# Eight low parts of the first expert table's weights made by GpSimd instead of VectorE

**Profile.** The page is one execution under the profiler, slowest core; times in us unless marked ns, Lnnn a source line. Parts: engine busy times, 40 slices in busy tenths (PEclk is TensorE's granted clock), DMA queues, the critical chain, the costliest instruction groups (busy, mean ns, idle before and its releaser), DMA issues.

```text
span 2502.2 us, 35461 instructions
## 1 busy us (share of the span) xinstructions
PE 2463.0 (98%) x13593; PEld 2236.5 (89%) x13593; DVE 1800.2 (72%) x3332; ACT 1167.5 (47%) x1970; POOL 541.9 (22%) x344
## 2 busy tenths in 40 slices
PE   8999999999999999999999999999999999999998
PEld 7788888999999999999999999788788888888887
DVE  7876678998998886799888987777786335533323
ACT  6555466467767786333333335444422223422222
POOL 3222165133222342365544400000000000000000
PEclk9999999999999999999999999999999999999999
DMA  4211345588888999999999972222374223233231
GB/s 169 69 61 43 118 144 173 188 313 317 323 297 296 343 395 336 390 389 390 390 393 391 389 272 75 84 97 84 131 266 163 96 91 108 76 101 101 97 98 42
DMA packets 191239, 519.15 MB, mean 207 GB/s; under 512 B 15896, under 2 KB 67096, under 8 KB 187872
## 3 DMA queue, kind: packets, MB, share of 16 engines
q1 hardware_dynamic: 154208, 382.66, 43.1%
q0 software_dynamic: 36864, 134.23, 14.5%
HBM read 464.34 MB, written 52.49 MB: 207 GB/s over the span
## 4 chain that ended last, share of the span: by engine, by line
PE 92%; DVE 5%; ACT 1%; issue 1%; DMA 0%; POOL 0%; DVEq 0%; SPq 0%; ACTq 0%
PE P L1266 28%; PE P L1268 28%; PE P L1267 28%; PE P L1611 2%; PE P L1273 1%; DVE wl L1723 1%; DVE D L1723 1%; ACT wh L2370 0%; PE P L1544 0%; PE P L1543 0%; PE P L1542 0%; PE P L1522 0%; PE P L1521 0%; PE P L1524 0%; PE P L1520 0%
## 5 line engine op out<-in xcount | busy, mean ns | idle before, releaser
L1266 PE MATMUL P<-XH,wh 128*128 128x512 f32 (+2 forms) x2272 | 847.2, 373 | 7.5 <-DVE wl L1723 5.3
L1268 PE MATMUL P<-XH,wl 128*128 128x512 f32 (+2 forms) x2272 | 824.8, 363 | 0.0
L1267 PE MATMUL P<-XL,wh 128*128 128x512 f32 (+2 forms) x2272 | 823.9, 363 | 0.0
L2370 ACT ACTIVATE wh<-raw 128x1024 fp32r<-128x1024 f32 x458 | 482.4, 1056 | 347.5 <-PE P L1268 339.9
L1723 DVE TENSOR_TENSOR wl<-raw,wh 128x1024 fp32r<-128x1024 f32 x418 | 507.6, 1222 | 74.1 <-ACT wh L2370 73.9
L1266 PEld LDWEIGHTS P<-XH,wh 128*128 128x128 f32 x2272 | 428.8, 189 | 53.3 <-DVE wl L1723 7.8
L1268 PEld LDWEIGHTS P<-XH,wl 128*128 128x128 f32 x2272 | 427.6, 188 | 47.5
L1267 PEld LDWEIGHTS P<-XL,wh 128*128 128x128 f32 x2272 | 428.7, 189 | 42.5 <-issue 1.9
L1266 PE MATMUL P<-AH,wh 128*128 128x384 f32 x1024 | 343.4, 335 | 1.7 <-DVE wl L1723 1.7
L1268 PE MATMUL P<-AH,wl 128*128 128x384 f32 x1024 | 342.6, 335 | 0.0
L1267 PE MATMUL P<-AL,wh 128*128 128x384 f32 x1024 | 342.6, 335 | 0.0
(11 more groups left out here) (329 smaller groups left out, 3284.8 us busy)
## 6 DMA issues: line engine op xcount, KB each, us to landing
raw<-wts SPq DMA_DIRECT2D x211, 512.0 KB, 3.6
raw<-ut SPq DMA_DIRECT2D x128, 512.0 KB, 6.6
raw<-vt SPq DMA_DIRECT2D x128, 512.0 KB, 12.1
hdram<-HID SPq DMA_DIRECT2D x64, 384.0 KB, 4.7
gdram<-GS SPq DMA_DIRECT2D x24, 1024.0 KB, 6.4
GI<-gdram SPq DMA_DIRECT2D x16, 1536.0 KB, 16.5
HI<-hdram SPq DMA_DIRECT2D x32, 768.0 KB, 16.7
AWC<-adat SPq DMA_DIRECT2D x64, 256.0 KB, 5.0
```

What stands on the lines that cost most here:

```text
L1266: e.matmul(bank, wh[:, w], H, start=start, stop=False)
L1267: e.matmul(bank, wh[:, w], L, start=False, stop=False)
L1268: return e.matmul(bank, wl[:, w], H, start=False, stop=stop)
L2370: return e.activation(dst, src, ACT.Copy)
```

**Timings so far.**

| | before |
|---|---|
| median of 3 runs | 2504.7 us (2503.89 to 2505.29) |
| span of the profiled execution | 2502.2 us |
| TensorE (PE) busy | 2463.0 us, 98% |
| TensorE weight load (PEld) busy | 2236.5 us, 89% |
| VectorE (DVE) busy | 1800.2 us, 72% |
| ScalarE (ACT) busy | 1167.5 us, 47% |
| GpSimd (POOL) busy | 541.9 us, 22% |
| granted TensorE clock, share of full | 0.996 |
| chain of work that ended last | PE 92%, DVE 5%, ACT 1%, issue 1% |

**Reference program.**

```python
q = (xc @ wq).reshape(PEER_CHUNK, PEER_HEADS, 2, PEER_HALF)
s = jnp.einsum('chpd,hpkd->chpk', q, subkeys).astype(jnp.float32)
s1, i1 = lax.top_k(s[:, :, 0], PEER_TOPK)
s2, i2 = lax.top_k(s[:, :, 1], PEER_TOPK)
...
cs, ci = lax.top_k(cand, PEER_TOPK)
eidx = jnp.take_along_axis(cidx, ci, axis=-1)
g = jax.nn.softmax(cs, axis=-1)
ug = jnp.take(u_table, eidx, axis=0)
vg = jnp.take(v_table, eidx, axis=0)
hid = jnp.einsum('cd,chkd->chk', xc, ug).astype(jnp.float32)
a = jax.nn.gelu(hid, approximate=False) * g
return jnp.einsum('chk,chkd->cd', a.astype(vg.dtype), vg)
```

**Patch.** The low part of eight more units, with numbers 57, 59, ... 71, is made by GpSimd. The first table's units are 49 (`U_U`) to 176, so these are its ninth, eleventh, ... 23rd. Which engine makes a unit's low part is asked by the two engines' `low`, by the load that reuses the unit's `raw` buffer, and by TensorE's wait ahead of the unit; the counts that they wait for follow from the same function.

```diff
 def low_on_pool(i):
-    return 5 <= i < U_WQ or U_WQ + 4 <= i < U_U
+    return 5 <= i < U_WQ or U_WQ + 4 <= i < U_U or U_U + 8 <= i < U_U + 24 and i % 2 == 1
```

**Predicted.** TensorE was taken to bound nearly the whole program, starving for VectorE's low parts only between about 460 and 500 us. Of 4.1 us of stalls 3 us would go: 2504.7 - 3 = 2501.7 us, range 2498.8 to 2505.0 us.

**Effect.** About level: a run takes 0.24% more time than it did.

| | before | after |
|---|---|---|
| median, 12 runs each, taken side by side | 2503.65 us (2502.67 to 2506.05) | 2511.14 us (2507.61 to 2512.42) |
| ratio of the times, with its 95% interval | 1 | 1.0024 (1.0016 to 1.0032) |
| the profiled execution's own time | | 2508.01 us |
| span of the profiled execution | 2502.2 us | 2506.2 us |
| VectorE busy | 1800.2 us | 1803.4 us |

The changed kernel is slower. The twelve times fall into two groups, five from 2507.6 to 2509.1 us and seven from 2511.1 to 2512.4 us; the profiled execution belongs to the lower one, so its trace explains the 4.0 us between the two spans and not the whole 7.5 us between the medians.

What follows compares the result with a forecast made beforehand.

Steps and rivals of the forecast that it cites:

- starves between 460 and 500 us: First table's stage: TensorE waits five times for `wl` while VectorE is busy 18.7 to 19.0 of every 20 us.
- the 4.1 us of stalls counted: TensorE's five waits for `wl`, 460 to 500 us; 24 missing matmuls at 0.171 us each make the same 4.1 us.
- GpSimd's longer subtraction is covered: First table's stage: a low part taking 1.2 us longer is asked for up to three units, some 12 us, ahead.
- But the relief won't be whole: ... so perhaps half is left: First table's stage: 6.1 us of relief before the last wait, perhaps halved by VectorE and GpSimd hindering each other.
- the 3 us that were to be gained: First table's stage: 3 us of TensorE's 4.1 us of stalls were expected to go.
- The forecast's own way to a slower kernel: Each GpSimd subtraction stretches two VectorE operations by 0.755 us, 1.51 against 1.219 us saved; 2507 us; slower by over 0.2%: 0.06.
- its 2.3 us of further delay: In the slower case, VectorE falls 2.3 us further behind through stretched operations in the first table's stage.
- gathers that queue behind low parts: In the slower case, gathers now queue behind low parts on GpSimd; with VectorE's delay it ends at 2507 us.

**Why the prediction was wrong.**

The change took 2511.14 us against 2503.65 us before, slower by 0.24% (interval 0.16% to 0.32%), where 2501.7 us and no change beyond 0.2% were forecast; the time lies outside the range given.

The main cause: while GpSimd subtracts, an instruction of VectorE with two operands that begins later waits for GpSimd's end. VectorE lost 11.9 us in this way for the 9.8 us that it was relieved of, and TensorE, which waits for VectorE in this stage, waited longer.

**What held.** TensorE bounds the first table's stage and starves between 460 and 500 us for low parts that VectorE makes: with VectorE relieved and nothing on GpSimd that reads, eight zero-fills in place of the subtractions, the kernel took 2499.08 us against 2504.67 us, and these waits were gone. The relief was worth even more (5.6 us) than the 4.1 us of stalls counted; a wait of 0.7 us for the indices, which the forecast had not counted, went with them. The estimate that GpSimd's longer subtraction is covered held too: in this stage no wait of TensorE was for a low part made by GpSimd.

**The step that failed** is "But the relief won't be whole: ... so perhaps half is left", from which came the 3 us that were to be gained; in their place 7.5 us were lost. It took the cost of the two engines hindering each other from one low part on VectorE that had taken 1.974 us in place of 1.219, some 0.75 us or so for each subtraction given away. But the hindrance is no drag, it is a full wait. Six instructions grew by 11.9 us together, five of them by some 2 us each (1.22 to 3.42 us for one), against 9.8 us saved, so VectorE ended 2.1 us behind where it should have been 9.8 us ahead. The one low part of 1.974 us was such a wait too, of which only the end was met. In the timelines of before, GpSimd runs an instruction with two inputs beside it:

```profile
425.50 1.29 POOL L2782 TENSOR_TENSOR AWB<-AWB,CBB 128x512 f32<-128x512 f32 x1 [4.57 <-DMA AWB<-adat]
425.90 1.97 DVE L1723 TENSOR_TENSOR wl<-raw,wh 128x1024 fp32r<-128x1024 f32 x1
```

VectorE's instruction ends 1.08 us after GpSimd's, as the one of 3.42 us does: so a subtraction of GpSimd's, 2.4 us long, could cost far more than 0.75 us. The forecast's own way to a slower kernel, two instructions stretched by 0.755 us per subtraction, gave 1.51 us per subtraction, and the profile gave 11.9 / 8 = 1.49. That its 2.3 us of further delay came so near to the 2.1 us was luck: not two instructions per subtraction were stretched, but one, by 1.3 to 2.2 us, at six of the eight. Its other part, gathers that queue behind low parts, was there (the first gather began at 489.92 us in place of 463.21), but with the fills a delay of 20 us cost nothing. The forecast gave a chance of 0.06 to slower by over 0.2%.

That this is the cause is shown by the fills, beside which the same two-operand instructions took 1.22 us, and by two kernels that moved only four low parts to GpSimd. Four made while VectorE ran its top-16 instructions, whose rows show a single input shape: 2500.77 us against 2504.67, faster. Four made a few units later, beside the two-operand index work: 2509.63 us, slower, with instructions of 3.42, 3.30 and 3.55 us in place of 1.22, 1.23 and 1.48.

**What was missed besides.** Two subtractions were saved ahead of the first wait for a low part (2.4 us) and two instructions stretched there (4.3 us), so the stretching came first and the relief later: the short waits joined into one of 2.83 us, and TensorE then ran at half its clock from 464.8 to 468.2 us, which cost 1.6 us. Just before 500 us VectorE's late indices held TensorE for 2.9 us where it had been 0.7. Longer waits (2.6 us as the weight loads count them) and the clock (1.6 us) come to about the 4.2 us that this stage grew by in the profile.

**What stays open.** The times of the changed kernel fall into two groups some 3 us apart, and both profiles are of the lower one, so they explain about 4 of the 7.5 us. A further stretch at half clock in the upper group was supposed, but wasn't seen. The recorded clocks fit it: the mean granted clock of the seven upper runs is 0.9943 and of the five lower ones 0.9954, and 0.0011 of 2510 us is 2.8 us, an estimate from figures rounded to 0.001. Where in the program this lies no profile shows. That the whole 7.5 us hang on the reading follows from the fills alone, with which the kernel took 2499.08 us.

**What to carry to other kernels.**

Before work is given to GpSimd, read in the timeline what VectorE runs at that very time, not how busy either engine is: beside the top-16 instructions (MAX8, FIND_INDEX8), whose rows show a single input shape, a subtraction of 2.4 us cost nothing, beside two-operand ones it cost about 2 us for 1.22 us saved. The profile counts such a wait as busy time of the waiting engine, so look for the same instruction with two durations, and take a long one as a wait whose price can be as much as the other engine's whole instruction. The Trainium skill warns of it in "Perfetto Trace Analysis", section "Optimizing Scalar/DVE Operations", that moving work between these two engines "might not help"; the runs here agree, with 2509.63 us for one choice of four units and 2500.77 us for another.

**What the runs showed of the hardware that was not expected.**

A very small instruction pays the same price as a large one: one of 128x128 elements that takes 0.28 us alone took 2.47 us behind GpSimd's subtraction. It works both ways: when both engines began at 462.92 us, VectorE's low part took its 1.22 us and GpSimd's took 3.46 us in place of 2.39. Fills by GpSimd, 2.98 us at a stretch, left VectorE's two-operand instructions at 1.22 us, but a small scaling with one input took 0.88 us beside a fill where it takes 0.17, and two casts 0.73 us where they take 0.24. And a wait of 2.83 us in front of TensorE was followed by a granted clock of 0.51 from 464.8 to 468.2 us, while the four separate waits in the kernel before, each shorter than 1 us in the matmul rows, were followed by none below 1.00 in their windows. Nor was the changed kernel's wait of 2.63 us for the indices, which ended at 500.14 us, followed by one: the window from 500 to 520 us shows 1.00.
